# Experts' slots taken one at a time on TensorE instead of two at a time

**Trace summary.** One profiled execution on the slowest core, in us unless ns is written; L12 is line 12 of the kernel. 1 busy time (PEld: TensorE's weight loads), 2 busy tenths in 40 slices (PEclk: granted clock), 3 DMA queues, 4 the chain that ended last, 5 costly groups with the idle time before them and its releaser, 6 DMA issues.

```text
span 1631.9 us, 15454 instructions
## 1 busy us (share of the span) xinstructions
PE 1524.0 (93%) x5482; PEld 802.4 (49%) x5482; DVE 839.5 (51%) x1752; ACT 391.0 (24%) x942; POOL 199.4 (12%) x257
## 2 busy tenths in 40 slices
PE   7999999999999999999599999989999888599996
PEld 3446455445555556644354444444554654345442
DVE  4332255313987886714645354376946553433236
ACT  2212354314002267512200000041025821100001
POOL 3221000002000004211011011220000412110001
PEclk9999999999999999999799999999999899699999
DMA  9658300212022214431889899840101042399994
GB/s 313 192 203 310 130 1 1 81 52 105 0 103 103 104 52 155 155 104 65 290 306 334 319 371 361 327 177 32 52 0 69 35 142 89 130 343 347 368 305 170
DMA packets 172489, 277.32 MB, mean 170 GB/s; under 512 B 13316, under 2 KB 101492, under 8 KB 172404
## 3 DMA queue, kind: packets, MB, share of 16 engines
q1 hardware_dynamic: 144468, 218.08, 38.7%
q0 software_dynamic: 8064, 29.36, 4.9%
q10 hardware_dynamic: 19872, 28.77, 4.8%
HBM read 251.97 MB, written 24.23 MB: 169 GB/s over the span
## 4 chain that ended last, share of the span: by engine, by line
PE 85%; DVE 7%; ACT 4%; issue 3%; DMA 1%; POOL 0%; ACTq 0%; DVEq 0%; POOLq 0%
PE psum L922 18%; PE psum L2183 15%; PE psum L395 13%; PE psum L2199 8%; PE psum L1736 7%; PE psum L666 4%; PE psum L289 2%; PE psum L2174 2%; PE psum L1357 2%; PE psum L1709 1%; PE psum L300 1%; ACT arena L1442 1%; PE psum L1389 1%; PE psum L650 1%; PE psum L1377 1%
## 5 line engine op out<-in xcount | busy, mean ns | idle before, releaser
L922 PE MATMUL psum<-arena 128*128 128x512 f32 (+1 forms) x864 | 298.0, 506 | 0.0
L395 PE MATMUL psum<-arena 128*128 128x512 f32 (+1 forms) x608 | 255.6, 576 | 4.8 <-issue 3.6
L2183 PE MATMUL psum<-arena 128*128 128x512 f32 x576 | 252.7, 597 | 3.0 <-DVE arena L318 3.0
L922 PEld LDWEIGHTS psum<-arena 128*128 128x128 f32 x864 | 163.5, 190 | 134.9 <-issue 126.1
L395 PEld LDWEIGHTS psum<-arena 128*128 128x128 f32 x608 | 114.2, 191 | 139.6 <-issue 136.7
L2183 PEld LDWEIGHTS psum<-arena 128*128 128x128 f32 x576 | 109.9, 192 | 140.5 <-issue 136.7
L2199 PE MATMUL psum<-arena 128*128 128x512 f32 x288 | 131.0, 598 | 4.1 <-issue 3.0
L2228 ACT ACTIVATE arena<-psum 128x256 f32<-128x256 f32 x36 | 13.8, 383 | 420.9 <-PE psum L2183 420.9
L1736 PE MATMUL psum<-arena 128*128 128x512 f32 x256 | 111.2, 593 | 2.9 <-DVE arena L1668 2.0
L1121 DVE SCALAR_TENSOR_TENSOR arena<-arena 128x512 f32<-128x512 f32 x120 | 90.2, 752 | 4.3
L2199 PEld LDWEIGHTS psum<-arena 128*128 128x128 f32 x288 | 51.8, 190 | 59.9 <-issue 59.9
(11 more groups left out here) (331 smaller groups left out, 1878.1 us busy)
## 6 DMA issues: line engine op xcount, KB each, us to landing
arena<-in_w_ada SPq DMA_DIRECT2D x24, 2048.0 KB, 8.2
arena<-in_w_gate SPq DMA_DIRECT2D x36, 1024.0 KB, 6.3
arena<-in_w_up SPq DMA_DIRECT2D x36, 1024.0 KB, 9.7
arena<-in_w_down SPq DMA_DIRECT2D x36, 1024.0 KB, 10.9
arena<-in_w_in SPq DMA_DIRECT2D x15, 2048.0 KB, 8.3
expert_out<-arena ACTq DMA_DIRECT2D x32, 512.0 KB, 7.7
arena<-in_w_out SPq DMA_DIRECT2D x6, 2048.0 KB, 7.7
arena<-feature_rows ACTq DMA_DIRECT2D x12, 512.0 KB, 5.3
```

Source lines behind the costliest of these rows:

```text
L395: i = PE.matmul(ps[:, 0:width], xT[:, k, t * P:(t + 1) * P], w[:, k, cols:cols + width], start=k == 0, stop=k == KC - 1)
L922: i = PE.matmul(ps[:, 0:n], w[:, k, f * P:(f + 1) * P], hT[:, k, ts[0] * P:ts[0] * P + n], start=k == 0, stop=k == KC - 1)
L2183: i = PE.matmul(ps[:], gxT[s % 2][:, k, :], w_gu[s % 3][:, k, :], start=k == 0, stop=k == KC - 1)
```

**Timings so far.**

| | before |
|---|---|
| time, median of 3 | 1632.3 us |
| profiled execution | 1633.33 us, span 1631.9 us |
| TensorE busy | 1524.0 us (93%) |
| VectorE busy | 839.5 us (51%) |
| chain that ended last | PE 85%, DVE 7%, ACT 4% |
| experts' share of that chain | L2183 15%, L2199 8% |
| gate-up products L2183 | 576 records, 252.7 us |
| down products L2199 | 288 records, 131.0 us |
| token transposes' copies L2244 (DVE) | 72, mean 681 ns |
| copies of a down product, half a slot, L2269 (DVE) | 64, mean 691 ns |
| hidden product L2250 (DVE) | 36, mean 415 ns |
| copy of the turned hidden values L2256 (DVE) | 36, mean 419 ns |

**Computes.**

```python
def hier_moe(h, p):
    """Top-1 expert group, then top-2 SwiGLU experts inside it."""
    ...
    comb = jnp.einsum("tk,tke->et", w_sel, jax.nn.one_hot(e_id, N_EXPERTS, dtype=jnp.float32))
    def expert(acc, ew):
        wg, wu, wd, cw = ew                       # (1024, 256), (1024, 256), (256, 1024)
        hid = jax.nn.silu(t @ wg) * (t @ wu)
        return acc + (cw[:, None] * (hid @ wd)).astype(acc.dtype), None
```

**Change tried.** TensorE took two slots at a time: both gate-up products, then for each of the two slots the transposes of the hidden values, the transposes of the tokens of the slot two further on, and the down product. Now it takes one: the gate-up product of slot s + 1, then the hidden transposes of slot s, the token transposes of slot s + 2 and the down product of slot s. ScalarE, VectorE and SyncE follow that order. VectorE's work between slots stays behind the same down product as before (`dve_places` and `dve_ada_bias` behind that of slot 3, `dve_row_tokens` behind 5, the wait for the final gain behind 13), and so does the release of the `ada_t` bank.

```diff
--- before.py
+++ after.py
@@ -2202,37 +2202,39 @@
         def pe_experts(l):
             for s in range(2):
                 pe_turn_tokens(l, s)
-            for s in range(0, NE + EXTRA[l], 2):
-                pe_gate_up(l, s)
-                pe_gate_up(l, s + 1)
-                for g in range(2):
-                    pe_hidden(l, s + g)
-                    pe_turn_tokens(l, s + g + 2)
-                    pe_down(l, s + g)
-                if s == 2 and l < LAYERS - 1:
+            pe_gate_up(l, 0)
+            for s in range(NE + EXTRA[l]):
+                if s + 1 < NE + EXTRA[l]:
+                    pe_gate_up(l, s + 1)
+                pe_hidden(l, s)
+                pe_turn_tokens(l, s + 2)
+                pe_down(l, s)
+                if s == 3 and l < LAYERS - 1:
                     kept.discard(bank_of["ada_t", l + 1])
-                if s == 4:
+                if s == 5:
                     pe_row_weights(l)
             pe_last_rows(l)
 
         def act_experts(l):
             NSL = NE + EXTRA[l]
-            for p in range(NSL // 2):
-                for g in range(2):
-                    s = 2 * p + g
-                    ACT.wait_ge(*at("gate_up", l, s))
-                    if p:
-                        ACT.wait_ge(*at("gate_up", l, s - 2, "drained"))
-                    else:
-                        ACT.wait_ge(*at("tokens", l, mts[l][-1]))
-                    ACT.activation(silg[g], bank("gate_up", l, s)[:, 0:FF], AF.Silu).then_inc(*up("gates_activated", "silu", l, s))
-                if 2 * p + 2 == NSL:
+
+            def silu(s):
+                ACT.wait_ge(*at("gate_up", l, s))
+                if s >= 2:
+                    ACT.wait_ge(*at("gate_up", l, s - 2, "drained"))
+                elif s == 0:
+                    ACT.wait_ge(*at("tokens", l, mts[l][-1]))
+                ACT.activation(silg[s % 2], bank("gate_up", l, s)[:, 0:FF], AF.Silu).then_inc(*up("gates_activated", "silu", l, s))
+            silu(0)
+            for s in range(NSL):
+                if s + 1 < NSL:
+                    silu(s + 1)
+                else:
                     a_step(ACT.activation(spare_root, ones[:, 0:1], AF.Sqrt))
-                for g in range(2 if 2 * p + 2 < NSL else 0):
-                    s = 2 * p + g
+                if s < NSL - 2:
                     ACT.wait_ge(*at("down", l, s, 0, "drained"))
                     ACT.wait_ge(*at("down", l, s, 1, "drained"))
-                    ACT.dma_start(out_dram[l][s * P:(s + 1) * P, :], yb[g]).then_inc(*up(f"expert_out_stored{g}", "stored", l, s, by=16))
+                    ACT.dma_start(out_dram[l][s * P:(s + 1) * P, :], yb[s % 2]).then_inc(*up(f"expert_out_stored{s % 2}", "stored", l, s, by=16))
 
         def dve_tokens_turned(l, s):
             if s >= NE + EXTRA[l]:
@@ -2277,32 +2279,27 @@
                 dve_row_streams(l, 0, NE)
             for s in range(2):
                 dve_slot_gain(l, s)
-            for s in range(0, last + 2, 2):
+            for s in range(last + 2):
                 dve_hidden(l, s)
                 dve_hidden_turned(l, s)
-                dve_hidden(l, s + 1)
                 dve_tokens_turned(l, s + 2)
                 if s == last and l == LAYERS - 1:
                     dve_near(l, inner(l)[0])
+                if s == last + 1:
+                    dve_near(l, inner(l)[l])
                 dve_down(l, s)
-                dve_hidden_turned(l, s + 1)
-                dve_tokens_turned(l, s + 3)
-                if s == last:
-                    dve_near(l, inner(l)[l])
-                dve_down(l, s + 1)
-                for g in range(2):
-                    dve_slot_gain(l, s + 2 + g)
-                if s == 2:
+                dve_slot_gain(l, s + 2)
+                if s == 3:
                     dve_places(l)
                     if l < LAYERS - 1:
                         dve_ada_bias(l + 1)
                     if EXTRA[l]:
                         dve_row_streams(l, NE, NE + EXTRA[l])
-                if s == 4:
+                if s == 5:
                     dve_row_tokens(l)
-                if s in (8, 10):
-                    dve_row_gain(l, (8, 10).index(s))
-                if s == 12:
+                if s in (9, 11):
+                    dve_row_gain(l, (9, 11).index(s))
+                if s == 13:
                     if l < LAYERS - 1:
                         dve_effs(l + 1)
                     else:
@@ -2710,8 +2707,8 @@
             for s in (1, 2):
                 SP.wait_ge(*at(*freed[s + 1]))
                 load_gu(s, None)
-            for s in range(0, NSL, 2):
-                for g in (s, s + 1):
+            for s in range(-1, NSL):
+                for g in range(s + 1, min(s + 2, NSL)):
                     if g + 3 < NSL:
                         if g + 3 == NE:
                             SP.wait_ge(*at("eid", l))
@@ -2719,7 +2716,7 @@
                             named[g + 3] = nc.values_load(rv[l]["eid_i"][0:1, g + 3:g + 4], engines=[mybir.EngineType.SP], min_val=0, max_val=NE - 1)
                         SP.wait_ge(*at("gate_up", l, g))
                         load_gu(g + 3, named.get(g + 3))
-                for g in (s, s + 1):
+                for g in range(max(s, 0), s + 1):
                     if g + 2 < NSL:
                         SP.wait_ge(*at("down", l, g, 1))
                         load_dn(g + 2, named.get(g + 2))
```

**Forecast.** TensorE was taken to set the pace in the experts' stage; gaps closed and opened, -4.1 + 5.7 + 1.5 + 1.5 + 1.9 + 0.5 = +7.0 us, gave 1639.3 us, range 1633.5 to 1645.0.

**Outcome.** The kernel now needs 1.1% more time.

The changed kernel takes 1652.62 us (median of 4 executions, 1648.43 to 1654.94) against 1632.29 us before. The ratio of the executions is 1.0111 with a 95% interval of 1.0088 to 1.0133: 18 us slower, 14 to 22 us.

A forecast was written before the change was run, and what follows sets the result against it.

The forecast's parts named there:

- The closed gap: Experts' stage, hidden transposes to down product: every slot takes 1.09 us, saving 0.23 us for each of 18 pairs, -4.1 us.
- The pause behind slot 3: Layer 0, before slot 5's product: TensorE waits for VectorE's bank 8.7 us instead of 3.0, +5.7 us.
- a lower clock behind it: Layer 0, after the long pause before slot 5's product: TensorE runs at a lower clock, +1.5 us.
- The wait for the final gain: End of layer 1: hidden product waits for the final gain with only 6.9 us of cover, +1.5 us.
- The gathers of finished slots: Experts' stage: gathers of finished slots come under the same pressure from shorter cover, +0.5 us.
- The last hidden product: Each layer's last pair: last hidden product stands behind the down product's copy, 0.95 us twice, +1.9 us.
- The forecast's rival: Slot 5 gets another bank; only slot 4's hidden transposes wait, about 2.5 us: near 1629.6 us; any faster result had 0.07.

**Why the direction was right and the size wrong.**

The kernel became slower as forecast, but by 18 us in place of 7. A slot is a block of 128 tokens for one expert. TensorE makes its gate-up product in 6.9 us, VectorE its hidden product (the gate's SiLU times the up values), and TensorE transposes that and makes the down product. As long as TensorE has gate-up products ahead of it that need nothing new from VectorE, they are VectorE's cover: it may be late by so much. **The main cause of the measured loss is that VectorE's work and waits at fixed places among the slots had two gate-up products of TensorE (13.7 us) as cover and now have one (6.9 us); VectorE works in order, so what it waits for stops TensorE too.** With pairs put back at these places alone, behind slot 3 and at the last two pairs of each layer, the kernel takes 1631.0 us, a ratio of 0.9984 (0.9972 to 0.9996) to the kernel before, where the changed kernel has 1.0111.

Point by point:

- *The closed gap, 4.1 us.* The prediction said that the second slot of each pair would no longer wait for VectorE's copy of the down product before it, 0.23 us for each of 18 pairs. This was right. A slot takes 11.39 us now and a pair took 23.10 us, so it is 0.3 us for each pair, a little more than forecast; the slots between the disturbed places gained 1.8 us in layer 0 and 2.1 us in layer 1.
- *The pause behind slot 3, 5.7 us, and 1.5 us for a lower clock behind it.* This was right. VectorE builds its tables behind slot 3's down product, slot 5's gate-up product got the bank of PSUM that VectorE frees behind them, and TensorE paused 8.63 us against 2.96 us. With slot 4's product alone put back behind slot 3's down product, the pause was 2.96 us again and the kernel took 1643.4 us. In the 10 us from the restart the granted clock was 0.77, and the product took 9.09 us against 7.13 us: 2.0 us, where the forecast's 1.5 us came from no row.
- *The wait for the final gain, 1.5 us.* At the end of layer 1 VectorE waits for the load of the final normalization's gain behind slot 13, and TensorE with it. This was right: 1.66 us.
- *The gathers of finished slots, 0.5 us.* This is the step that failed. The prediction said that they come under the same pressure and put 0.5 us for it, worked out from no row. Slot 13's output is copied, stored and gathered back per token, and only then weighed by VectorE (multiplied by its router's weight and added to the residual), and that sequence doesn't shorten when TensorE's cover does. The chain of waits of the changed kernel has it (start us, us, what):

```profile
...
1599.34 0.70 DVE arena L2271
...
1600.12 7.43 DMA expert_out<-arena
...
1608.31 0.94 POOL arena L2336
1609.24 0.30 issue
1609.55 5.86 DMA arena<-expert_out,arena
...
1616.71 1.28 DVE arena L2268 x2
1617.99 0.34 DVE arena L2252
...
```

  From the copy of slot 13's down product to the landing of the second gather it is 16.1 us (1599.34 to 1615.40), 7.43 us of them for the store and 5.86 us for the gather. In the kernel before, the weighing began 14.8 us behind that down product, its second operation 16.1 us behind it, and neither waited. In the changed one VectorE was ready some 9.6 us behind it and then idled for 4.43 and 1.09 us ahead of slot 14's copies; slot 15's hidden product came behind them, TensorE waited 6.00 us, and its clock fell (granted clock 0.59 from 1617 to 1627 us, 6.45 us for a down product of 3.67 us). With that weighing moved from ahead of slot 14's copies to ahead of slot 15's, the wait was 1.20 us, the stretch 6.2 us shorter and the kernel took 1644.9 us. The length is no constant: in layer 0 the same sequence took 19.6 us, 6.65 us for the store and 10.18 us for the gather, which ran with the DMA engines' share at 1.04 (1056 to 1066 us). By the Trainium skill, "DMA: Bandwidth & Descriptors", section "Anatomy of one DMA — SWDGE (gpsimd) path", a DMA issued by GpSimd, as the gather is, has a fixed cost of some 2 us, mostly the completion behind its last byte, and the rest goes by its bytes; by the page's formula I estimate 3.2 us for the gather's 512 KB. The trace doesn't agree: the gather took 5.86 us, with other gathers beside it and the share at 0.75 (1609 to 1616 us). The store, issued by ScalarE, took 7.43 us at a share of 0.86 (1600 to 1607 us). What made them so long was not measured.
- *The same in layer 0* was not in the sum. There the weighing stands ahead of the last slot's copies, VectorE waited 2.77 and 2.29 us for gathers, and TensorE's products of the last rows, which read what VectorE copies behind that, paused 2.79 us and ran slowly behind it: 4.8 us. The rows of VectorE and then of TensorE:

```profile
...
1062.90 1.28 DVE L2381 SCALAR_TENSOR_TENSOR arena<-arena 128x1024 f32<-128x1024 f32 x1 [2.77 <-DMA arena<-expert_out,arena]
1066.48 1.28 DVE L2383 SCALAR_TENSOR_TENSOR arena<-arena 128x1024 f32<-128x1024 f32 x1 [2.29 <-DMA arena<-expert_out,arena]
...
1068.42 1.61 PE L2152 MATMUL psum<-arena 128*128 128x512 f32 x2 [2.79 <-DVE arena L2268]
...
```

  With the last two pairs of both layers put back, layer 0's last rows took their old 20.6 us, the last pair of either layer its old 23.0 us, and the kernel 1638.0 us. No run moved layer 0's weighing alone, so for this layer the gathers' part is read from the trace.
- *The last hidden product, 0.95 us for each layer.* It was 1.0 us for the last pair of layer 0. In layer 1 the gathers hid it until the weighing was moved; then TensorE waited 1.20 us there.

In sum, the two tails cost 1.0 + 4.8 + 10.7 = 16.5 us in the traces, where the prediction had 1.9 + 1.5 + 0.5 = 3.9 us; that is 12.6 us of miss. The time ahead of the first slot (-3.0 us) and between the layers' slots (+2.9 us), which the change doesn't touch, cancel in these two traces. The 2.9 us don't follow from layer 0's later end: with the weighing moved in layer 1 alone, layer 0 ended as late as in the changed kernel and this stretch took 338.6 us, and with pairs put back at all places layer 0's end was the old one and it took 342.0 us. Single executions of the kernel before lay between 1626.7 and 1637.2 us, so a difference of 3 us in one stretch of a single trace has little weight. The forecast's rival, in which slot 5 gets another bank and all other waits stay covered (1629.6 us), didn't occur. Its time comes out of the prediction's terms only if the last pairs' 1.9 us are lost all the same (1632.3 - 4.1 - 3.0 + 2.5 + 1.9).

**What to carry to other kernels.**

Before two units of work in flight become one, list each wait for a DMA and each long block that another engine has in program order between the units, with the time from its cause to its end; then compare that with the new cover, not with whether it waited before. A store, a gather back and the operation on it make one sequence (16 us in layer 1 here, 20 us in layer 0) that doesn't shorten with the cover, and an empty idle column in the old trace doesn't say how much slack it had. If the finer order gains at each unit, keep the coarse one where such blocks stand, or move the blocks behind the work that feeds the busy engine.

**What the runs showed of the hardware.**

- The same pause can cost more or less in clock. A pause of 2.96 us before slot 5's product was followed by a product of 7.13 us in the kernel before and in the run with the place behind slot 3 alone put back, with a granted clock of 1.00 over the 10 us; in the run with all places put back a pause of 2.95 us was followed by 8.58 us, at 0.84:

```profile
...
876.31 8.58 PE L2183 MATMUL psum<-arena 128*128 128x512 f32 x16 [2.95 <-DVE arena L318]
...
1033.03 3.70 PE L2199 MATMUL psum<-arena 128*128 128x512 f32 x8 [1.42 <-DMA arena<-in_w_down]
...
```

- The second row of it shows TensorE waiting 1.42 us for down weights. Such a wait stands in neither the kernel before nor the changed one; the run with the place behind slot 3 alone put back has one of 0.35 us. In the run with all places put back the DMA engines' share was 1.02 to 1.04 from 960 to 1020 us, ahead of the wait. This suggests that the loads have little slack left; no run tried it.
- The row weights (24 records of 2 columns, L2089) are followed by a slow gate-up product in layer 0: 8.81 us in the changed kernel against 7.03 us for the next, at a granted clock of 0.81 against 1.00, though TensorE doesn't pause there; and in the kernel before 15.68 us for a pair of products against 13.90 us. In layer 1, behind 16 such records, the product took 7.11 us.
